# Two of four trailing pool groups on GpSimd, and seven convolution taps from TensorE to VectorE

## What was changed

The trailing means of groups 0 and 1 are computed by GpSimd, with a separate subtraction over the whole row; VectorE does groups 2 and 3 and starts group 2 behind both of GpSimd's. Seven taps come ahead of group 2 in place of one ahead of each of groups 1 and 2. The weight splits for the pool half of the output projection come directly behind the first pool group's copy on ScalarE, and ahead of the pool groups on VectorE. The parts of groups 0 and 1 are split behind group 2, those of groups 2 and 3 behind group 3. TensorE makes six rounds of tile 2, and VectorE its last seven taps.

```diff
-PE_ROUNDS = {2: ROUNDS, 3: ROUNDS - 1}
+PE_ROUNDS = {2: ROUNDS - 2, 3: ROUNDS - 1}
-CONV_STEP, POOL_STEP = 11, (0, 1, 1, 0)
+CONV_STEP, POOL_STEP = 11, (0, 0, 7, 0)
+POOL_GROUPS = 2
...
+            pool.wait_ge(pin_zeroed, 1)
+            done = 0
+            for g in range(POOL_GROUPS):
+                evacuated(pool, SLOT["p", g])
+                src = p_in = pin[:, g, :]
+                for j in range(g + 1):
+                    back = 1 << j
+                    pool.tensor_tensor(win[:, j % 2, WMAX:], src[:, WMAX:], src[:, WMAX - back:-back],
+                                       ALU.add).then_inc(pool_step, 1)
+                    done += 1
+                    pool.wait_ge(pool_step, done)
+                    src = win[:, j % 2, :]
+                short, pd = (2 << g) - 1, work[g]
+                pool.tensor_scalar(pd[:, short:], src[:, WMAX + short:], 1.0 / (short + 1), None,
+                                   ALU.mult).then_inc(pool_step, 1)
+                pool.tensor_tensor(pd[:, 0:short], src[:, WMAX:WMAX + short], rcount[:, 0:short],
+                                   ALU.mult).then_inc(pool_step, 1)
+                done += 2
+                pool.wait_ge(pool_step, done)
+                pool.tensor_tensor(pd[:, :], pd[:, :], p_in[:, WMAX:], ALU.subtract).then_inc(pd_ready, 1)
...
                 act.activation(pin[:, g, WMAX:], slot_ap(n), ACT.Copy).then_inc(evac[n % NS], 1)
-                if g % 2:
-                    if g == 1:
-                        split_hi(2 * B_OUTP)
-                        split_hi(2 * B_OUTP + 1)
-                    for i in (g - 1, g):
+                if g == 0:
+                    split_hi(2 * B_OUTP)
+                    split_hi(2 * B_OUTP + 1)
+                if g >= POOL_GROUPS:
+                    for i in (2 * g - 4, 2 * g - 3):
...
             run_taps(CONV_STEP, (0, 1))
             dve.wait_ge(pin_zeroed, 1)
-            for g in range(PG):
+            split_lo(2 * B_OUTP)
+            split_lo(2 * B_OUTP + 1)
+            for g in range(POOL_GROUPS, PG):
...
-                run_taps(POOL_STEP[g], (0, 1))
+                run_taps(POOL_STEP[g], (0, 1, 2))
                 evacuated(dve, n)
+                if g == POOL_GROUPS:
+                    dve.wait_ge(pd_ready, POOL_GROUPS)
...
-                        run_taps(1, (0, 1))
+                        run_taps(1, (0, 1, 2))
...
-                if g % 2:
-                    if g == 1:
-                        split_lo(2 * B_OUTP)
-                        split_lo(2 * B_OUTP + 1)
-                    for i in (g - 1, g):
+                if g >= POOL_GROUPS:
+                    for i in (2 * g - 4, 2 * g - 3):
...
-            run_taps(3 * TAPS, (3, 0, 1))
-            dve.wait_ge(tap_done[3], TAPS - QUAD * PE_ROUNDS[3])
-            evacuated(dve, SLOT["conv", 2])
+            run_taps(4 * TAPS, (3, 0, 1, 2))
+            for c in PE_TILES:
+                dve.wait_ge(tap_done[c], TAPS - QUAD * PE_ROUNDS[c])
```

More of the change, by code:

```diff
@@ L380, in build_trunk @@
         dve_step = sem("dve_step")
+        pool_step = sem("pool_step")
         pin_zeroed = sem("pin_zeroed")
```

## What the kernel has to compute

```python
def conv_pool_mixer(h, w_in, conv_w, conv_b, ln_g, ln_b, pool_w, pool_scale, w_out):
    z = h @ w_in
    a_in, p_in = z[..., :2 * CONV_DIM], z[..., 2 * CONV_DIM:]
    a = a_in[..., :CONV_DIM] * jax.nn.sigmoid(a_in[..., CONV_DIM:])
    a = causal_depthwise_conv(a, conv_w, conv_b)            # 31 taps, 512 channels
    a = jax.nn.silu(layer_norm(a, ln_g, ln_b))
    groups = [trailing_mean_minus_self(p_in[..., i * POOL_GROUP:(i + 1) * POOL_GROUP], w)
              for i, w in enumerate(POOL_WINDOWS)]          # windows 2, 4, 8, 16
    p = jnp.stack(groups, axis=2)
    p = jnp.einsum("blgc,gcd->blgd", p, pool_w).reshape(bsz, L, POOL_DIM) * pool_scale
    return jnp.concatenate([a, p], axis=-1) @ w_out
```

## Baseline

| | |
|---|---|
| time, median of three | 1085.41 us |
| profiled execution | 1085.42 us, span 1083.3 us |
| TensorE busy | 1066.2 us (98%) |
| VectorE busy | 805.3 us (74%) |
| ScalarE busy | 530.0 us (49%) |
| GpSimd busy | 30.8 us (3%) |
| chain that ended last | TensorE 94%, VectorE 3%, ScalarE 1%, issue 1% |

### One profiled run, no edit

The page is one execution under the profiler, slowest core; times in us unless marked ns, Lnnn a source line. Parts: engine busy times, 40 slices in busy tenths (PEclk is TensorE's granted clock), DMA queues, the critical chain, the costliest instruction groups (busy, mean ns, idle before and its releaser), DMA issues.

```text
span 1083.3 us, 19578 instructions
## 1 busy us (share of the span) xinstructions
PE 1066.2 (98%) x8174; PEld 990.5 (91%) x8174; DVE 805.3 (74%) x1158; ACT 530.0 (49%) x794; POOL 30.8 (3%) x85
## 2 busy tenths in 40 slices
PE   7999999999999999999999999999999999999997
PEld 6998999999999999999999777787898898898897
DVE  6898988786786786789563468757886796796785
ACT  6323455544454454456653155535554554454564
POOL 5040000000000000000000000000000000000000
PEclk9999999999999999999999999999999999999999
DMA  7352222134134225222232221232134135134221
GB/s 218 118 145 58 79 79 91 54 98 148 40 118 123 74 78 156 79 66 91 79 118 79 78 79 59 78 98 78 58 107 148 40 117 156 40 117 125 71 78 79
DMA packets 100468, 102.76 MB, mean 95 GB/s; under 512 B 3802, under 2 KB 96716, under 8 KB 100380
## 3 DMA queue, kind: packets, MB, share of 16 engines
q1 hardware_dynamic: 98780, 99.12, 29.3%
q0 software_dynamic: 1536, 2.32, 1.0%
q10 hardware_dynamic: 64, 0.07, 0.0%
HBM read 97.12 MB, written 2.10 MB: 92 GB/s over the span
## 4 chain that ended last, share of the span: by engine, by line
PE 94%; DVE 3%; ACT 1%; issue 1%; DMA 0%; DVEq 0%; ACTq 0%
PE ps L1854 55%; PE ps L2060 28%; PE ps L2131 4%; PE ps L1901 2%; PE ps L1990 1%; PE ps L2092 1%; PE ps L2242 1%; PE ps L2223 1%; PE ps L1862 0%; DVE w_lo L530 0%; DVE conv L1332 0%; DMA xin<-in_x_dram 0%; PE ps L2162 0%; PE ps L2119 0%; DVE w_lo L569 0%
## 5 line engine op out<-in xcount | busy, mean ns | idle before, releaser
L1854 PE MATMUL ps<-u_lo,w_hi 128*128 128x264 f32 (+1 forms) x1120 | 299.5, 323 | 1.5 <-DVE u_lo L1291 1.5
L1854 PE MATMUL ps<-u_hi,w_hi 128*128 128x264 f32 (+1 forms) x1120 | 295.3, 320 | 0.0
L1854 PE MATMUL ps<-u_hi,w_lo 128*128 128x264 f32 (+1 forms) x1120 | 294.6, 319 | 0.0
L2060 PE MATMUL ps<-c_lo,w_hi 128*128 128x264 f32 (+1 forms) x868 | 245.8, 283 | 0.6 <-DVE w_lo L569 0.6
L2060 PE MATMUL ps<-c_hi,w_hi 128*128 128x264 f32 (+1 forms) x868 | 244.9, 282 | 0.0
L2060 PE MATMUL ps<-c_hi,w_lo 128*128 128x264 f32 (+1 forms) x868 | 244.6, 282 | 0.0
L1854 PEld LDWEIGHTS ps<-u_lo,w_hi 128*128 128x128 f32 x1120 | 184.8, 188 | 20.0 <-issue 4.7
L523 ACT ACTIVATE w_hi<-raw 128x1024 fp32r<-128x1024 f32 x118 | 123.7, 1056 | 160.3 <-PE ps L1854 133.2
L1854 PEld LDWEIGHTS ps<-u_hi,w_hi 128*128 128x128 f32 x1120 | 185.9, 188 | 16.5 <-issue 1.2
L1854 PEld LDWEIGHTS ps<-u_hi,w_lo 128*128 128x128 f32 x1120 | 185.6, 188 | 15.4
L530 DVE TENSOR_TENSOR w_lo<-raw,w_hi 128x1024 fp32r<-128x1024 f32 x118 | 143.7, 1223 | 69.5 <-ACT w_hi L523 69.1
(11 more groups left out here) (264 smaller groups left out, 1303.1 us busy)
## 6 DMA issues: line engine op xcount, KB each, us to landing
raw<-in_ffn_w_dram SPq DMA_DIRECT2D x64, 1024.0 KB, 5.6
raw<-in_gla_w_in_dram SPq DMA_DIRECT2D x12, 1024.0 KB, 5.6
raw<-in_cp_w_in_dram SPq DMA_DIRECT2D x8, 512.0 KB, 5.5
raw<-in_cp_w_out_dram SPq DMA_DIRECT2D x4, 1024.0 KB, 5.2
raw<-in_gla_w_out_dram SPq DMA_DIRECT2D x4, 1024.0 KB, 5.2
shifted<-conv_in POOLq DMA_DIRECT2D x32, 69.5 KB, 2.1
xin<-in_x_dram SPq DMA_DIRECT2D x4, 512.0 KB, 5.4
raw<-in_cp_w_in_dram SPq DMA_DIRECT2D x2, 1024.0 KB, 5.1
```

Of the source, the lines that this page charges most:

```text
L1854: last = mm(ps[:, n % NS, c:c + b - a], l, r[:, a - origin:b - origin], start=(k == 0 and i == 0), stop=(k == count - 1 and i == 2))
L2060: last = mm(bank, l[:, 0, j, :], r, start=(fresh and j == 0 and m == 0), stop=(j == KD // 2 - 1 and m == 2), skip_group_check=not fresh)
```

## Measured

Run time went up by 0.82%.

The changed kernel took 1094.69 us, the median of four runs (1093.11 to 1094.86), against 1085.56 us before (1085.37 to 1085.8, four runs): a ratio of 1.0082 with a 95% interval of 1.0067 to 1.0097, or 9.1 us more. The profiled execution took 1093.11 us, the least of the four; what the other three spent 1.6 us more on stays open, since no trace of them exists.

A forecast was written before the change was run, and what follows sets the result against it. VectorE was taken to set the end of the stage. The second convolution 0.4 us later plus 4.1 us more for the last taps gave 4.5 us, nothing after absorbing it: 1089.9 us, range 1087.8 to 1093.5.

The forecast's parts named there:

- VectorE ends the stage: Up to the variance: VectorE sets the end, so moving work onto it makes the kernel slower, chance 0.83.
- Taking 1.8 us from TensorE's first convolution: First convolution: two of tile 2's eight rounds dropped, 1.83 us, lost again by the second convolution.
- VectorE waits for the early weight splits: Before the pool groups: VectorE, out of taps near 82 us, idles some 4 us for ScalarE's splits.
- the seven taps beside GpSimd: Beside GpSimd's second pool group: VectorE does its seven taps by near 93 us, when GpSimd's four passes end.
- The estimate of 1.04 us for a pass of GpSimd: GpSimd's pool passes: an addition takes twice a 0.52 us fill; four passes end near 93 us.
- a late map costs only its lateness: First pool map to second convolution: map at about 99.2 us, second convolution 0.4 us later than before.
- the taps at the end: Behind the last map on VectorE: twelve taps take 9.05 us against 4.96 for seven, 4.1 us more.
- the prediction's other way: First map at 96.9 us, twelve taps at 0.69: 1.7 us more, 1087.1 us; chance of within 0.2%: 0.11.
- The price of a dependent tap: Last seven taps on VectorE, all of tile 2, each needing the one before: 0.8 us each.

## Review

### Why the prediction was right in direction and too small in size

**The main cause.** The forecast was 1089.9 us, between 1087.8 and 1093.5, and 1094.69 us were measured. Most of the 9.1 us came from the pool groups on GpSimd and the order that VectorE's work took around them, through a late first pool map (TensorE's product of the first pool group with its weights). TensorE stopped 5.33 us ahead of that map, the maps then ran at the low clock, and the last taps on VectorE began 4.8 us later than before (114.62 against 109.84 us). With GpSimd's groups and that order alone, the seven moved taps put back on TensorE, the kernel was 7.2 us slower than before (1092.25 us). With those taps moved alone, and no pool group on GpSimd, it was 3.7 us slower (1088.72 us) and no such stop was left. The two add to 10.9 us, more than the 9.1 us of both together, so GpSimd's groups with their order cost 5.4 to 7.2 us, and the moved taps 1.9 to 3.7. Making the low parts of the first two groups ahead of the third group on VectorE, and not behind it, cut the stop to 0.6 us and took 4.1 to 4.5 us off the changed kernel (1090.17 us).

**Right: slower, because VectorE ends the stage.** Up to the variance, TensorE has at most as much to do as before, and its wait there stayed 0.98 us while it came 8.05 us later. Taking 1.8 us from TensorE's first convolution brought nothing in the end, as forecast: with the taps alone the maps did come about 2 us sooner, and VectorE spent 10.21 us on fourteen taps behind them in place of 4.96 us on seven.

**Right: VectorE waits for the early weight splits.** Some 4 us were forecast, and 4.35 us were measured. The splits ran on ScalarE from 84.90 us, against a forecast of 85.4, and the second group was copied behind them. No run puts the splits back, so what this early place of theirs cost by itself stays open.

**Wrong: the seven taps beside GpSimd.** The prediction let VectorE's seven taps run at the usual 0.69 us while GpSimd made the second pool group, both ending near 93 us, and had the first map begin at 99.2 us. The taps took 7.89 us in place of 4.8, VectorE began the third pool group at 96.19 us, and the map began at 101.81. With GpSimd's passes over the second group replaced by fills, which read nothing and took 5.9 us in all, the same seven taps took 4.84 us and the kernel became 2.2 to 2.6 us faster (1092.11 us). Its first map began 31.7 us after the first convolution, not 34.4; put behind the first convolution of the changed kernel, that is 99.2 us, the forecast's figure. So the slow taps account for the map's 2.6 us of lateness against the forecast. With no taps beside them, three of GpSimd's passes shrank from 1.41, 1.87 and 1.73 us to 1.07, 1.53 and 1.32. So each engine held the other up here, and what held the taps was not that GpSimd was busy or wrote. The Trainium skill states on the page "SBUF — State Buffer", section "Who interferes with whom", that a VectorE instruction with two SBUF inputs contends with a GpSimd instruction that reads SBUF, and not with one that only writes it. The trace agrees: 7.89 us beside passes that read, 4.84 us beside fills. The estimate of 1.04 us for a pass of GpSimd, twice a fill, was right for its additions with no taps beside them (1.07 us) but low for the multiply (1.53) and the subtraction (1.32).

**Wrong: that a late map costs only its lateness.** The forecast put TensorE's second convolution, which follows the first two maps, 0.4 us later than before; it began at 104.79 us, 4.5 us later (before: 100.34). Of what the forecast lacks, 2.6 us are the map's later start (101.81 against the forecast 99.2), and 1.4 us the two maps, which took 2.98 us where they had taken 1.6. The granted clock had fallen from 1.00 to 0.50, the 1.2 GHz level, during the stop, and came back between 103 and 106 us; the convolution itself lost 0.3 us (6.70 against 6.37). The prediction had a stop of 2.3 us in its own sum (projections done at 96.9 us, map at 99.2) and priced the matmuls behind it at full clock. Even the shorter stop of 2.63 us in the kernel with the fills was followed by maps of 2.60 us.

**Mis-sized: the taps at the end.** The forecast was 9.05 us for twelve taps, on the view that the last seven are all of one tile, each needing the one before. They took 8.23 us, 0.69 us each, which is 3.3 us more than before and not 4.1: by the order in which the kernel picks tiles, four of the seven had already been taken ahead of the maps, and the last three alternated with another tile. The price of 0.69 us stood in the prediction's other way. The price of a dependent tap, 0.8 us, was right: where five such taps did end the row, in the kernel with the taps moved and no work on GpSimd, they came 0.80 us apart.

**The sum, corrected.** The forecast was 0.4 us at the second convolution and 4.1 us at the last taps, 4.5 us in all. The map's later start adds 2.6 us, the low clock 1.4 us at the maps and 0.3 us in the convolution, and the taps take 0.8 us back: 8.0 us, against the 8.05 us by which the wait for the variance came later. That the taps were priced too high was luck: it hid 0.8 us of the miss. The profiled execution took 7.7 us more (1093.11 against 1085.42), and the median rose by 9.1; the rest of 1.4 us has no trace to show it. There are two candidates. The first convolution began at 67.45 us in this execution, 0.55 us sooner than before, while in four of the six other kernels that were tried TensorE waited 0.3 to 0.7 us for a DMA just ahead of it. And the clock stays low for different times: the seven rounds of the second convolution took 6.70 us in one trace and 7.82 in another. Neither is shown.

### What to carry to other kernels

Before work goes to GpSimd, ask what VectorE does in those microseconds: where both read SBUF, seven two-input taps of VectorE took 7.89 us in place of 4.84, and three of GpSimd's passes grew by 0.34 to 0.41 us each. When results come from a slower engine, let the consumer's next step follow as soon as they are there, ahead of other work; here that order alone was worth 4.1 to 4.5 us. And when the engine that ends a stage gets more to do, a gain on the other one is not had, even if that one is busy for 98% of the span: taking 1.8 us from TensorE made the kernel 3.7 us slower.

### What the runs showed of the hardware that was not expected

- On GpSimd, a one-input multiply of 128x527 took 1.56 us, more than the two-input additions and subtractions of 128x528 at 1.07 to 1.33 us, all with VectorE idle; a fill of the same size took 0.54 to 0.55.
- The VectorE weight splits, of two inputs each, lost no time beside GpSimd: 2.36 us for two, as in the kernel before. The GpSimd addition that began 0.9 us ahead of their end took 1.90 us in place of 1.07, also where VectorE had nothing else to do.
- Clock lost in a stop was paid behind it by whatever came next: the mean's matmuls took 3.86 us behind a stop of 7.2 us, 3.71 behind one of 4.42, and 2.02 behind one of 2.31, where the granted clock stayed at 1.00. The length of the stop alone does not order the cost: the seven rounds that followed the first two maps took 6.70 us behind a stop of 5.33 us, 7.33 behind one of 5.7, 7.82 behind one of 3.0 and 6.99 behind one of 2.63, against 6.37 with no stop.
